# Differential attention: where the lines of the distance bias are made and stored

## The edit

The lines of the bias no longer belong to `Heads`. A class `BiasLines` holds the tables and the two line buffers, in an area that is first written late in the input projection (`v_tok`, whose copies now wait for the last two stores). The tables are loaded after the second tile of x and the constants. A side phase `SomeLines` makes lines 0 and 1 between the squares of the first half of x (`Collect`), and lines 2 to 7 between the steps of the norm of that half. `Heads` now loads lambda alone, into the scratch tile `tmp`, and fetches window, values and queries at once.

```diff
+class BiasLines:
+    def __init__(self, k, at):
+        self.one_hot, self.rel = k.area(at, LINE)[0:BUCKETS, :], k.area(at + LINE, HEADS_B)[0:BUCKETS, :]
+        self.sb = [k.area(at + LINE + HEADS_B + i * LINE, LINE) for i in range(2)]
...
+class SomeLines(Phase):
+    def __init__(self, lines, heads, idle):
+        self.steps = idle + len(heads)
+    def sync(self, sp):
+        for _ in range(self.idle):
+            yield
+        for h in self.heads:
+            sp.wait_ge(*self.k.units.done(("line", h, 2)))
+            sp.do.dma_start(lines.lines[h], lines.sb[h % 2]).then_inc(*lines.stored[h % 2].mark(h))
+            yield
+    def tensor(self, pe):
...
+        for h in self.heads:
+            pe.wait_ge(*lines.tables_in("rel_bias"))
+            for i in range(3):
+                unit = k.units.take(("line", h, i))
+                pe.wait_ge(*k.units.free(("line", h, i)))
+                pe.do.matmul(unit[:, 0:third], lines.rel[:, h:h + 1].broadcast_to([BUCKETS, P]),
+                             lines.one_hot[:, i * third:(i + 1) * third], start=True, stop=True, skip_group_check=True).then_inc(
+                    *k.mm.mark(("line", h, i)))
+            yield
+    def scalar(self, ac):
...
+        for h in self.heads:
+            if h >= 2:
+                ac.wait_ge(*lines.stored[h % 2](h - 2))
+            for i in range(3):
+                ac.wait_ge(*k.mm(("line", h, i)))
+                ac.do.copy(lines.sb[h % 2][:, i * third:(i + 1) * third], k.units.view(("line", h, i))[:, 0:third]).then_inc(
+                    *k.units.mark(("line", h, i)))
+            yield
 class Begin(Phase):
...
                     for dst, src in ((k.const, "const"), (k.vec, "vec")):
                         sp.do.dma_start(dst[:, :], k.a[src]).then_inc(*k.consts.mark(src))
+                    self.lines.load(sp)
 class InProj:
...
-        a, b = (Chain(Collect(self.norm[h], lambda i, h=h: k.tile_in[h][i]("x")), self.norm[h]) for h in range(2))
-        self.phases = [(Begin(k), []), (a, []), (InHalf(self, 0), [b]), (InHalf(self, 1), []), (InRest(self), [])]
+        collect = [Collect(self.norm[h], lambda i, h=h: k.tile_in[h][i]("x")) for h in range(2)]
+        b = Chain(collect[1], self.norm[1])
+        self.lines = BiasLines(k, k.own + 3 * JT * T)
+        self.phases = [(Begin(k, self.lines), []), (collect[0], [SomeLines(self.lines, range(2), 0)]),
+                       (self.norm[0], [SomeLines(self.lines, range(2, HEADS_B), 2)]), (InHalf(self, 0), [b]), (InHalf(self, 1), []), (InRest(self), [])]
 class Heads(Phase):
...
     def sync(self, sp):
         sp.wait_ge(*self.proj.q.over())
-        for dst, src in ((self.one_hot, k.a["one_hot"]), (self.rel, k.a["rel_bias"]),
-                         (self.lam, k.a["lam"].broadcast_to([P, 4 * HEAD]))):
-            sp.do.dma_start(dst, src).then_inc(*self.bias_in.mark(src.tensor.name))
-        for h in range(HEADS_B):
-            sp.wait_ge(*k.units.done(("line", h, 2)))
-            sp.do.dma_start(self.lines[h], self.lines_sb[h % 2]).then_inc(*self.line_stored[h % 2].mark(h))
-        sp.wait_ge(*self.line_stored[0](HEADS_B - 2))
-        sp.wait_ge(*self.line_stored[1](HEADS_B - 1))
-        sp.wait_ge(*self.on_vector("nlam"))
+        for over in self.bias_lines.over():
+            sp.wait_ge(*over)
+        sp.do.dma_start(self.lam, k.a["lam"].broadcast_to([P, 4 * HEAD])).then_inc(*self.lam_in.mark("lam"))
         self.fetch_head(sp, 0)
         self.fetch_queries(sp, 0)
         self.fetch_queries(sp, 1)
```

More of the change, by code:

```diff
@@ L717, in gpsimd, with load, over @@
             yield
+class BiasLines:
+    def __init__(self, k, at):
+        self.k = k
+        self.one_hot, self.rel = k.area(at, LINE)[0:BUCKETS, :], k.area(at + LINE, HEADS_B)[0:BUCKETS, :]
+        self.sb = [k.area(at + LINE + HEADS_B + i * LINE, LINE) for i in range(2)]
+        self.lines = k.dram("bias_lines", [HEADS_B, P, LINE])
+        self.tables_in, self.stored = Sig(k, "bias_tables_in", 16), [Sig(k, f"line{i}_stored", 16) for i in range(2)]
+        self.third = LINE // 3
+    def load(self, sp):
+        for dst, src in ((self.one_hot, "one_hot"), (self.rel, "rel_bias")):
+            sp.do.dma_start(dst, self.k.a[src]).then_inc(*self.tables_in.mark(src))
+    def over(self):
+        return [self.stored[0](HEADS_B - 2), self.stored[1](HEADS_B - 1)]
@@ new lines @@
+class SomeLines(Phase):
+    def __init__(self, lines, heads, idle):
+        self.k, self.lines, self.heads, self.idle = lines.k, lines, heads, idle
+        self.steps = idle + len(heads)
+    def sync(self, sp):
+        lines = self.lines
+        for _ in range(self.idle):
[5 more added lines that the diff above has]
+    def tensor(self, pe):
+        k, lines, third = self.k, self.lines, self.lines.third
+        for _ in range(self.idle):
+            yield
[9 more added lines that the diff above has]
+    def scalar(self, ac):
+        k, lines, third = self.k, self.lines, self.lines.third
+        for _ in range(self.idle):
+            yield
+        for h in self.heads:
[5 more added lines that the diff above has]
+                    *k.units.mark(("line", h, i)))
+            yield
@@ L720, with __init__ @@
 class Begin(Phase):
-    def __init__(self, k):
-        self.k = k
+    def __init__(self, k, lines):
+        self.k, self.lines = k, lines
     def sync(self, sp):
@@ L878, in vector @@
             ve.wait_ge(*k.mm(("v_turned", j)))
+            for over in self.proj.lines.over():
+                ve.wait_ge(*over)
             ve.do.tensor_copy(self.proj.v_tok[:, :, j * P:(j + 1) * P], tiles(k.units.view(("v_turned", j)), P)).then_inc(
@@ L2984, with __init__ @@
 class Heads(Phase):
-    def __init__(self, k, proj):
-        self.k, self.proj, self.q_t = k, proj, proj.q_t
+    def __init__(self, k, proj, bias_lines):
+        self.k, self.proj, self.q_t, self.bias_lines = k, proj, proj.q_t, bias_lines
         work = [k.area(i * T, T) for i in range(14)]
[L2990 to L2993, removed]
+        self.lam = k.tmp[:, 0:4 * HEAD]
         self.dots, self.nlam = k.small[:, 0:2], k.small[:, 2:3]
@@ L3003, in __init__ @@
         self.out = Slots(k, "weighed", [k.bank(6), k.bank(7)])
-        self.bias_in, self.line_stored = Sig(k, "bias_in", 16), [Sig(k, f"line{i}_stored", 16) for i in range(2)]
+        self.lam_in = Sig(k, "lam_in", 16)
         self.window_in, self.v_in, self.q_in = ([Sig(k, f"{n}{i}_in", 16) for i in range(2)]
@@ L3053, in fetch_head @@
         k, i = self.k, h % 2
-        window = bass.AP(tensor=self.lines.tensor, offset=self.lines[h].offset + P - 1, ap=[[LINE - 1, P], [1, T]])
+        window = bass.AP(tensor=self.bias_lines.lines.tensor, offset=self.bias_lines.lines[h].offset + P - 1, ap=[[LINE - 1, P], [1, T]])
         if h >= 2:
@@ L3073, in tensor @@
     def tensor(self, pe):
[L3074 to L3082, removed]
+        k = self.k
         for i in range(3):
@@ L3135, in scalar @@
     def scalar(self, ac):
[L3136 to L3143, removed]
         ac.wait_ge(*self.on_vector("dots"))
@@ L3178, in vector @@
         k, lam, v = self.k, self.lam, self.on_vector
-        ve.wait_ge(*self.bias_in(k.a["lam"].tensor.name))
+        ve.wait_ge(*self.lam_in("lam"))
         for i in range(2):
@@ L3188, in vector @@
         ve.do.tensor_scalar(self.nlam, self.nlam, -LAMBDA_INIT, None, ALU.add).then_inc(*v.mark("nlam"))
-        ve.wait_ge(*self.line_stored[0](HEADS_B - 2))
-        ve.wait_ge(*self.line_stored[1](HEADS_B - 1))
         self.run(lambda h, b: self.scores_ve(ve, h, b), lambda h, b: self.combine_ve(ve, h, b), lambda h, b: None,
@@ L3306, in phases_of @@
     attn = AttnProj(k, mlp0.norm)
-    heads = Heads(k, attn)
+    heads = Heads(k, attn, proj.lines)
     heads_over = [lambda: heads.o_ready(HEADS_B - 1)]
```

## What the kernel has to compute

```python
def _diff_attention(x, k_sh, v_sh, w_q, lam, subln_g, w_o, rel_bias, lambda_init):
    q = (x @ w_q).reshape(bsz, t, 2 * B_HEADS, B_HEAD_DIM)
    lam_full = (jnp.exp(jnp.sum(lamf[0] * lamf[1])) - jnp.exp(jnp.sum(lamf[2] * lamf[3]))
                + lambda_init)
    for blk in range(t // Q_BLOCK):
        ...
        s = jnp.einsum('bqhd,bkhd->bhqk', qb, kb).astype(jnp.float32) * scale
        bias = rel_bias[_t5_bucket(k_pos[None, :] - q_pos[:, None])]
        s = jnp.where(allowed, s + bias[None, :, None], -jnp.inf)
        p = jax.nn.softmax(s, axis=-1)
        attn = p[:, :, 0] - lam_full * p[:, :, 1]
        o = jnp.einsum('bhqk,bkhe->bqhe', attn, vb)
        ...
```

## Where the time went without the edit

| | before |
|---|---|
| median of 3 runs | 4186.81 us (4182.44 to 4188.53) |
| profiled execution, own time | 4182.73 us |
| profiled execution, span | 4180.7 us |
| mean granted TensorE clock | 0.916 |
| TensorE busy | 3621.3 us (87%) |
| VectorE busy | 1731.0 us (41%) |
| ScalarE busy | 1411.9 us (34%) |
| GpSimd busy | 939.2 us (22%) |
| chain that ended last: TensorE, VectorE, ScalarE, DMA | 73%, 16%, 7%, 1% |

### One profiled run, no edit

The page is one execution under the profiler, slowest core; times in us unless marked ns, Lnnn a source line. Parts: engine busy times, 40 slices in busy tenths (PEclk is TensorE's granted clock), DMA queues, the critical chain, the costliest instruction groups (busy, mean ns, idle before and its releaser), DMA issues.

```text
span 4180.7 us, 58617 instructions
## 1 busy us (share of the span) xinstructions
PE 3621.3 (87%) x25664; PEld 3008.5 (72%) x25664; DVE 1731.0 (41%) x2643; ACT 1411.9 (34%) x2228; POOL 939.2 (22%) x439
## 2 busy tenths in 40 slices
PE   6994479999958888878899999899777788999997
PEld 5873468776758778866788888678566667888885
DVE  2005434564257777745211213522277653111125
ACT  4114334455423323234211212332366533122122
POOL 3210024343300000033322223332000233222222
PEclk9996579899979899988999999899799998999998
DMA  3210022344431111032211112223422321111112
GB/s 123 64 42 8 0 91 80 120 128 145 143 98 52 38 58 38 13 111 66 65 46 51 46 51 71 89 98 136 189 91 94 108 76 61 51 47 50 51 56 86
DMA packets 135054, 316.43 MB, mean 76 GB/s; under 512 B 11504, under 2 KB 60912, under 8 KB 133648
## 3 DMA queue, kind: packets, MB, share of 16 engines
q1 hardware_dynamic: 134800, 312.69, 22.7%
HBM read 249.21 MB, written 63.44 MB: 75 GB/s over the span
## 4 chain that ended last, share of the span: by engine, by line
PE 73%; DVE 16%; ACT 7%; issue 2%; DMA 1%; POOL 1%; SPq 0%; DVEq 0%; ACTq 0%
PE psum L480 57%; PE psum L2202 4%; DVE arena_float L3206 2%; PE psum L2121 1%; PE psum L2309 1%; PE psum L3080 1%; DVE tmp L2709 1%; ACT x_t L703 1%; PE psum L538 1%; PE psum L1992 1%; PE psum L3120 1%; DVE rena_float L523 1%; DVE x_t L666 1%; DVE arena_float L3223 1%; PE psum L1106 1%
## 5 line engine op out<-in xcount | busy, mean ns | idle before, releaser
L480 PE MATMUL psum<-arena_float32r,arena_float32r 128*128 128x512 f32 x11328 | 2632.8, 394 | 108.2 <-POOL arena_float32r L419 46.0
L480 PEld LDWEIGHTS psum<-arena_float32r,arena_float32r 128*128 128x128 f32 x11328 | 2150.1, 190 | 582.1 <-POOL arena_float32r L419 50.0
L419 POOL TENSOR_TENSOR arena_float32r<-rena_float,arena_float32r 128x1024 fp32r<-128x1024 f32 x340 | 824.6, 2429 | 1677.6 <-ACT arena_float32r L412 1677.5
L412 ACT CAST arena_float32r<-rena_float 128x1024 fp32r<-128x1024 f32 x340 | 354.0, 1044 | 588.2 <-DMA rena_float<-in_w_down 298.7
L2709 DVE TENSOR_TENSOR tmp<-tmp 128x512 f32<-128x512 f32 x128 | 103.7, 842 | 507.8 <-ACT tmp L2696 507.8
L2202 PE MATMUL psum<-rena_float,rena_float 64*64 64x64 f32 x7168 | 253.9, 233 | 48.7 <-DVE rena_float L2260 23.2
L2202 PEld LDWEIGHTS psum<-rena_float,rena_float 64*64 64x64 f32 x7168 | 243.3, 148 | 63.1 <-DVE rena_float L2260 25.2
L2696 ACT ACTIVATE tmp<-psum 128x512 f32<-128x512 f32 x128 | 71.2, 595 | 466.7 <-PE psum L480 466.7
L2757 DVE TENSOR_TENSOR x_t<-x_t,psum 128x1024 f32<-128x1024 f32 (+1 forms) x64 | 61.0, 954 | 379.7 <-PE psum L480 379.7
L2284 POOL TENSOR_TENSOR rena_float<-rena_float,const 128x512 f32<-128x512 f32 x16 | 21.5, 1342 | 548.1 <-ACT rena_float L2170 548.1
L1595 DVE SCALAR_TENSOR_TENSOR rena_float<-x_t,vec,rena_float 128x511 f32<-128x511 f32 (+1 forms) x96 | 98.3, 1038 | 92.8 <-ACT rena_float L1588 92.8
(11 more groups left out here) (306 smaller groups left out, 3445.5 us busy)
## 6 DMA issues: line engine op xcount, KB each, us to landing
rena_float<-in_w_up SPq DMA_DIRECT2D x80, 512.0 KB, 3.5
rena_float<-in_w_down SPq DMA_DIRECT2D x80, 512.0 KB, 3.4
rena_float<-in_w_in SPq DMA_DIRECT2D x32, 512.0 KB, 3.5
queries<-x_t SPq DMA_DIRECT2D x8, 2048.0 KB, 6.5
ena_float<-queries SPq DMA_DIRECT2D x32, 512.0 KB, 3.9
rena_float<-in_w_kv SPq DMA_DIRECT2D x24, 512.0 KB, 3.5
x_t<-in_x_t SPq DMA_DIRECT2D x32, 256.0 KB, 6.3
rena_float<-in_w_out SPq DMA_DIRECT2D x16, 512.0 KB, 3.5
```

The costliest lines, as they stand in the source:

```text
L412: ac.do.copy(self.split(i)[0], self.whole(i)).then_inc(*self.high.mark(i))
L419: po.do.tensor_tensor(low, self.whole(i), high, ALU.subtract).then_inc(*self.low.mark(i))
L480: done = pe.do.matmul(out[:, half(h if self.h is None else n % 2)], part[:, kk, cols], x[:, kk, half(h)], start=first, stop=kk == self.kt ...
```

## Forecast, written ahead of the run

The prediction took the chain of waits between queries and scores, and ScalarE's program order at the start, as the bounds: 38.5 us taken out less 9.5 us added gives 29 us less, 4158 us, range 4146 to 4170.

## On the chip

Change in run time: -0.32%.

| | before | after |
|---|---|---|
| median of 7 runs | 4186.74 us (4182.44 to 4188.53) | 4172.51 us (4166.67 to 4175.58) |
| profiled execution, own time | 4182.73 us | 4171.42 us |
| profiled execution, span | 4180.7 us | 4169.6 us |
| mean granted clock | 0.916 | 0.919 |
| first product of the input projection starts | 35.38 us | 53.78 us |

The ratio of after to before is 0.9968, 95% interval 0.9957 to 0.9980: 14.2 us less, where 29 were forecast. The last three rows of the table cut the difference of the spans (11.1 us less) into pieces. Up to the first product the changed kernel loses 18.4 us, and 1.3 more up to the end of the queries. Between the queries and the scores it wins 36.2 us (57.39 against 21.24). After the first scores it loses 5.4 us again.

A forecast was written before the change was run, and what follows sets the result against it.

The forecast's parts named there:

- The step that failed: At the program's start: the clock is 1.00, so a line's product should take about half of its 1.3 us.
- The rest of the start: Before the first input product: ScalarE, working in program order, loses 9.5 us, most likely between 5 and 16.
- 5 us on the sums of squares: Sums of squares: ScalarE waits for tables and three products and makes six copies (2.9 us), about 5 us.
- 4.5 on the norm: Norm: 18 copies (8.8 us) between the casts, partly in idle time, delay the next steps by about 4.5 us.
- ScalarE's order: At the start: ScalarE works in program order, so line copies between squares and casts cost 9.5 us.
- that row: Between last query block and first scores: 24 line products take 31.10 us at a granted clock of 0.50.
- The gap between queries and scores: From lambda wait to queries' landing: products, copies and stores leave the chain, 48.4 us become 10, 38.5 taken out.
- the prediction left 10: Remaining loads before the scores: 6.45 us plus about half of 6.59 us, 10 us in all.
- The strongest way to a slower kernel: At the start: line products bring the clock to 0.50, the start loses 50 us, kernel 4198 us; slower 0.02.

## Review

### Why the prediction was right on the direction and wrong on the size

**The main cause.** Moving the lines took 36.2 us out of the gap between the queries and the scores and put 18.4 us in front of the first input product; the kernel went from 4186.7 to 4172.5 us. The 18.4 us are so many because a line's product takes 1.30 us at the start too: 18 of them, 23.37 us without a pause, carry the whole norm, and ScalarE waits 0.75 to 0.80 us for each before a copy of 0.48.

**The step that failed** was: the clock at the start is 1.00, so a line's product takes half of its 1.3 us. The page prints 1.00 there, but its clock record has no entry before 40.9 us (57.2 in the changed kernel). The products themselves show the lower level, 1.2 GHz: the kernel before runs its first 11 input products in 5.1 us (0.46 us each) and then 45 in 10.4 us (0.23 each), all under a printed 1.00. With filler products ahead of the lines the record began at 7.2 us; lines 0 and 1 then took 0.69 us a product at the upper level, and lines 2 to 7 took their 1.30 us under a printed 0.50 (the kernel stayed at 4172.7 us). In the Trainium skill, "TensorE: Matmul & The Clock Gate", section "What's actually happening", the lower rate is the state of rest and activity lifts it; by that the start has to be read as low until something says otherwise, and the trace agrees for the input products (0.46 us, then 0.23), but not for the lines' products, of which 23.37 us lifted nothing. The Trainium skill, "TensorE: Matmul & The Clock Gate", section "Seeing it yourself", warns against trusting the clock's entries in the trace without a cross-check. Here the durations are that check: they agree with the entries that exist, and not with what is printed before the first.

**The rest of the start** came out right in the sum, and partly by luck. The prediction put 5 us on the sums of squares and 4.5 on the norm, 9.5 in all, and had the product at half its time. The start cost 18.4: 7.1 in the squares (which wait for the tables at 9.35 us and then for three products of 1.3) and 11.3 in the norm. When the products were made to run at the upper level for most of the way, by taking them over 128 rows instead of 32, the first input product started at 44.54 us: 9.2 us over the 35.38 of before, and the kernel took 4163.4. That is near the 9.5, but as 6.9 in the squares, whose first three products still took 1.3 us each, and 2.3 in the norm: one part too small, one too large. With products in a single pass over rounded tables (float32r) it started at 42.91, 7.5 us over, and the kernel took 4158.7. So the product's duration accounts for about all of the 8.9 us that the term was short. ScalarE's order, which the prediction took for the limit, was not the limit in the changed kernel; with the one-pass products it was in part, beside waits for stores of lines (10.97 and 2.71 us), which the prediction did not name.

**Why the clock stayed low** through 23.4 us of products, where the dense input products were followed by a rise after 5.5 us before and 3.4 after, is narrowed down but not settled. The lines' products use 32 of 128 rows. With products of the same type, number and columns over 128 rows the clock rose 3.8 us after the first, so pauses and the order of instructions are not the reason. But that run also put tiles with many ones in place of a table with a single one per column, and weights of ones in place of the bias values; rows and values are not separated. The kernel before had shown the same in its gap, 31.10 us of these products at 0.50 throughout, and the prediction copied that row without asking why a busy engine was at the lower level.

**The gap between queries and scores** was put at 38.5 us less and gave 36.2. What is left is the landing of the queries: about 12.2 us, where the prediction left 10. The wait for the queries alone is 10.91 us, against 6.59 before. The loads of lambda, window, values and queries are now issued right behind the last store of queries (2 MB), where before 43 us lay between that store and the loads of window, values and queries. The mechanism was right and the term 2.3 us too large.

**Not foreseen at all** were 5.4 us that the attention gave back in the profiled executions, nearly all in its first five heads (heads 2 to 4: 107.5 us for 103.2). The work of VectorE and ScalarE is the same; TensorE's clock is at its lower level for 39.8 us of the first five heads instead of 34.4. Filler products in the gap before the scores left heads 0 to 3 at 130.5 us (130.6 without, 126.7 before) and the kernel at 4171.2. They ended 2.5 us before the scores, and the clock fell again, so whether the gap has a part in it is not settled. But the change alone does not explain it: heads 0 to 3 took 128.8 us in the kernel with fillers at the start of the program, 128.8 with one-pass products and 128.3 over 128 rows, all behind the same gap. What moves them stays open, and so does how much of it the medians hold: they differ by 3 us more than the two profiled executions.

**The sum of the misses.** The kernel gained 14.2 us where 29 were forecast. Of the 14.8 us between them 8.9 are the start, 2.3 the gap, 5.4 the attention and 1.3 the stretch from the first input product to the end of the queries, less the roughly 3 us by which the medians differ more than the profiled executions.

**The strongest way to a slower kernel**, as the prediction had it, was that the line products bring the clock to 0.50 and the input products behind them run at half speed for some 40 us. The clock was at the lower level already, and it rose 3.4 us after the first input product: 96 of them took 23.63 us after, 24.61 before.

### What to carry to other kernels

In all kernels here TensorE started at its lower level, so work that is moved to the start should be priced at the duration measured at that level (here 1.30 us a product, not 0.65) until a trace shows a rise, whatever clock is printed there; check by dividing the first dense products into groups. A gap that looks idle may be idle in one engine only: put the moved products' time beside the chain through that stage (here 18 × 1.30 us against 17 us of norm) before adding up the copies. And where a busy engine shows the lower level, as the lines did in the kernel before, ask why before halving its time elsewhere.

### What the runs showed of the hardware that was not expected

- A float32 product of 32 rows, 128 by 384, took 1.30 us at the lower level and 0.69 at the upper; over 128 rows 1.3 and 0.69. The rows that are used change nothing in its time, but in these runs the clock rose behind products of 128 rows (3.8 us after the first) and not behind 23.4 and 31.1 us of products of 32 rows, whose table was also mostly zeros.
- Weights of 32 rows took as long to load as other weights at the lower level: 0.33 us both for the lines and for the norm's products of 128 rows.
- A granted clock of 1.00 printed before the first entry of the record says nothing: the same 36 instructions took 23.4 us under a printed 1.00 and, in a kernel whose record began earlier, under 0.50.
- In the kernel with one-pass products a store of 0.6 MB that was issued at 15.08 us, behind the first loads, landed 10.97 us later; one of the same size at 32.68 us took 2.71.
